# Branch and output projections of a hybrid decoder block: float32 products exchanged for three products of rounded parts and remainders

### What does this kernel compute?

```python
def hybrid_mixer(h, ...):
    ...
    y_a = gla_branch(z_gla, ...)
    y_b = rwkv7_branch(z_rwkv, ...)
    gates = jax.nn.sigmoid(z_gate.astype(jnp.float32)).astype(h.dtype)
    g_a, g_b = _split(gates, (D_MODEL, D_MODEL))
    merged = g_a * (y_a @ w_branch_a) + g_b * (y_b @ w_branch_b)
    return merged @ w_out

def reference(x, ...):
    h = rms_norm(x, norm_mix_g[l])
    x = x + hybrid_mixer(h, ...)
    h = rms_norm(x, norm_ffn_g[l])
    x = x + moe_ffn(h, ...)          # top 4 of 32 experts, clamped SwiGLU
    return rms_norm(x, norm_final_g)
```

### Which lines change?

The branch and output products are computed as three float32r matmuls each. ACT copies each weight block (four pieces of 128 x 512), `yA`, `yB` and the merged tiles to rounded parts, and DVE subtracts those to get the remainders. Each of the two engines does so in step with the tiles. The tiles are taken two by two from one branch, so that one ring block is used up at a stretch. The rounded parts lie where `w2s_1` lies later, so its load now waits until all eight squares of the output tiles are taken.

```diff
         more("vs")
     z(("vb", ITERS - 1))
     more("vb")
-    for m in range(KD):
-        z(("ba", m))
-        z(("bb", m))
+    for mm in range(KD // 2):
+        for key in ("ba", "bb"):
+            z((key, 2 * mm))
+            z((key, 2 * mm + 1))
     for m in range(4):
         for tt in range(NT):
             z(("out", m, tt))
...
         w_hi = over_next("w_hi", [P, 2, KD, 256])
         gates = sb("gates", [P, 16, T])
         gates_end = nc.sbuf_base
+        y_lo = over_next("y_lo", [P, 2, KD, T])
         yA = sb("yA", [P, KD, T])
         yB = sb("yB", [P, KD, T])
         kept_to_end = nc.sbuf_base
...
         mb("skipped_branches", [P, (kept_to_end - nc.sbuf_base) // 4])
         w1s = mb("w1s", [P, KD, 2 * FF])
         w2s = mb("w2s", [P, FF // P, D])
+        branch_hi = over_next("branch_hi", [P, 4, KD, T])
         w2s_1 = mb("w2s_1", [P, FF // P, D])
         with nc.sbuf_tensor("xsg", [P, NT, D], F32) as xsg:
             pass
...
         b_ready, gexp_ready, gprep_ready = sem("b_ready"), sem("gexp_ready"), sem("gprep_ready")
         gsq_ready, yA_ready = sem("gsq_ready"), sem("yA_ready")
         merged_ready, x1_ready, xsg_ready = sem("merged_ready"), sem("x1_ready"), sem("xsg_ready")
+        branch_hi_ready, branch_lo_ready = sem("branch_hi_ready"), sem("branch_lo_ready")
+        y_hi_ready, y_lo_ready = sem("y_hi_ready"), sem("y_lo_ready")
+        merged_hi_ready, merged_lo_ready = sem("merged_hi_ready"), sem("merged_lo_ready")
         low_rows_ready, rstd2_ready = sem("low_rows_ready"), sem("rstd2_ready")
         mask_sel, route_ready, gexpo = sem("mask_sel"), sem("route_ready"), sem("gexpo")
         mean_ready, last_sums = sem("mean_ready"), sem("last_sums")
...
 
             width = RANK if blocks[n][0] == "lr" else 256
             return w_hi[:, n % 2, :, 0:width], w_lo[:, n % WRING, :, 0:width], wring[:, n % WRING, :, 0:width]
+
+        first_branch = block_index[("wa", 0)]
+        branch_blocks = blocks[first_branch:]
+        HALF = KD // 2
+
+        def branch_parts(q):
+
+            n = first_branch + q
+            return branch_hi[:, 2 * (q % 2)], w_lo[:, n % WRING], wring[:, n % WRING]
+
+        y_parts = ((branch_hi[:, 3], y_lo[:, 0], yA), (branch_hi[:, 1], y_lo[:, 1], yB))
+        merged_lo, merged_hi = w_hi[:, 0], w_hi[:, 1]
 
         def wslot(kind, it):
             return wring[:, block_index[(kind, it)] % WRING]
...
                     sp.dma_start(w2a2[64:128, :], rwkv_a2[0]).then_inc(lora_in, 16)
                     sp.dma_start(g2[:, :], rwkv_g2[0]).then_inc(lora_in, 16)
                     sp.dma_start(gup[:, :], gla_gate_up[0]).then_inc(lora_in, 16)
+            sp.wait_ge(sumsq_ready, 3 + 8)
             for k in range(2):
                 sp.dma_start(w2d_1[:, 2 * k:2 * k + 2, :], w2v[1, :, 2 * k:2 * k + 2, :]).then_inc(w2_1_in, 16)
             sp.wait_ge(xsg_ready, 4 * NT)
...
                     await_filled(act, last_tile(*blocks[n - 2]))
                 hi, _, slot = w_parts(n)
                 act.activation(hi, slot, ACT.Copy).then_inc(w_hi_ready, 1)
+
+            def branch_split(q):
+
+                n = first_branch + q
+                act.wait_ge(w_in_ready[n % WRING], ring_count[n])
+                if q == 1:
+                    act.wait_ge(yB_ready, ITERS)
+                if q >= 2:
+                    await_filled(act, last_tile(*blocks[n - 2]))
+                hi, _, slot = branch_parts(q)
+                for k in range(0, KD, 2):
+                    act.activation(hi[:, k:k + 2, :], slot[:, k:k + 2, :], ACT.Copy).then_inc(branch_hi_ready, 1)
+
+            def y_split(which):
+
+                hi, _, y = y_parts[which]
+                for k in range(0, KD, 2):
+                    if which == 0 and k == 0:
+                        act.wait_ge(yA_ready, ITERS)
+                    if which == 1:
+                        act.wait_ge(yB_ready, k // 2 + 1)
+                    act.activation(hi[:, k:k + 2, :], y[:, k:k + 2, :], ACT.Copy).then_inc(y_hi_ready, 1)
+
+            def merged_split(m):
+
+                act.wait_ge(merged_ready, m + 1)
+                act.activation(merged_hi[:, m, :], gates[:, m, :], ACT.Copy).then_inc(merged_hi_ready, 1)
 
             rows = [
                 (R_MIXG, 8, norm_mix_g[0]), (R_W0, 8, rwkv_w0[0]), (R_A0, 8, rwkv_a0[0]), (R_KK, 8, rwkv_k_k[0]),
...
                     drains(act.activation(ys4[:, :, CH * h:CH * h + CH], view(name, 4, CH), ACT.Copy), name)
                 more("y")
                 y_root(it)
+                if not n:
+                    y_split(0)
                 more("vs")
 
             for j in range(2):
...
             for it in range(ITERS):
                 round_(it)
             y_rstd_back(ITERS - 1)
+            branch_split(0)
             for tile, _, stop in PIECES[ITERS - 1, "vb"]:
                 if stop == KD:
                     take(*tile)
+            y_split(1)
+            branch_split(1)
+            for mm in range(HALF):
+                branch_split(2 * mm + 2)
+                if mm < HALF - 1:
+                    branch_split(2 * mm + 3)
+                for m in (2 * mm, 2 * mm + 1):
+                    merged_split(m)
+            branch_split(KD + 1)
 
             def split_biases():
 
...
                 act.activation(b2f[:, :], b_raw[:, 2, :], ACT.Copy).then_inc(b_hi_ready, 1)
 
             for m in range(4):
+                if 1 <= m < 3:
+                    branch_split(KD + m + 1)
                 for tt in range(NT):
                     await_drained(act, ("out", m, tt))
-                    act.activation(gates[:, KD + 2 * m + tt, :], xs[:, tt, 256 * m:256 * m + 256], ACT.Square,
+                    act.activation(branch_hi[:, 1, 2 * m + tt, :], xs[:, tt, 256 * m:256 * m + 256], ACT.Square,
                                    accum_out=stat[:, 16 + 4 * tt + m:17 + 4 * tt + m]).then_inc(sumsq_ready, 1)
                 if m == 2:
                     split_biases()
...
             y_rstds(ITERS - 1)
 
 
-            for m in range(KD):
-                await_filled(dve, ("ba", m))
-                drains(dve.tensor_tensor(gates[:, m, :], gates[:, m, :], view(("ba", m), T), ALU.mult), ("ba", m))
-                await_filled(dve, ("bb", m))
-                drains(dve.tensor_tensor(gates[:, KD + m, :], gates[:, KD + m, :], view(("bb", m), T), ALU.mult), ("bb", m))
-                dve.tensor_tensor(gates[:, m, :], gates[:, m, :], gates[:, KD + m, :], ALU.add).then_inc(merged_ready, 1)
+            def split_branch(q):
+
+                hi, lo, slot = branch_parts(q)
+                for k in range(0, KD, 2):
+                    dve.wait_ge(branch_hi_ready, HALF * q + k // 2 + 1)
+                    dve.tensor_tensor(lo[:, k:k + 2, :], slot[:, k:k + 2, :], hi[:, k:k + 2, :].bitcast(F32),
+                                      ALU.subtract).then_inc(branch_lo_ready, 1)
+
+            def split_y(which):
+
+                hi, lo, y = y_parts[which]
+                for k in range(0, KD, 2):
+                    dve.wait_ge(y_hi_ready, HALF * which + k // 2 + 1)
+                    dve.tensor_tensor(lo[:, k:k + 2, :], y[:, k:k + 2, :], hi[:, k:k + 2, :].bitcast(F32),
+                                      ALU.subtract).then_inc(y_lo_ready, 1)
+
+            def split_merged(m):
+
+                dve.wait_ge(merged_hi_ready, m + 1)
+                dve.tensor_tensor(merged_lo[:, m, :], gates[:, m, :], merged_hi[:, m, :].bitcast(F32),
+                                  ALU.subtract).then_inc(merged_lo_ready, 1)
+
+            split_y(0)
+            split_branch(0)
+            split_y(1)
+            for mm in range(HALF):
+                split_branch(2 * mm + 1)
+                if mm:
+                    split_merged(2 * mm - 2)
+                    split_merged(2 * mm - 1)
+                for m in (2 * mm, 2 * mm + 1):
+                    await_filled(dve, ("ba", m))
+                    drains(dve.tensor_tensor(gates[:, m, :], gates[:, m, :], view(("ba", m), T), ALU.mult), ("ba", m))
+                split_branch(2 * mm + 2)
+                for m in (2 * mm, 2 * mm + 1):
+                    await_filled(dve, ("bb", m))
+                    drains(dve.tensor_tensor(gates[:, KD + m, :], gates[:, KD + m, :], view(("bb", m), T), ALU.mult),
+                           ("bb", m))
+                    dve.tensor_tensor(gates[:, m, :], gates[:, m, :], gates[:, KD + m, :], ALU.add).then_inc(merged_ready, 1)
+            split_merged(KD - 2)
+            split_merged(KD - 1)
+            split_branch(KD + 1)
             dve.wait_ge(x_in, 2 * 16)
 
             quarters = ident[:, :].rearrange("p (q e) -> p q e", e=E)
...
                                              op0=ALU.mult, op1=ALU.add).then_inc(b_lo_ready, 1)
 
             for m in range(4):
+                if 1 <= m < 3:
+                    split_branch(KD + m + 1)
                 for tt in range(NT):
                     name = ("out", m, tt)
```

(44 more changed lines are left out.)

### What does the profiler show before the change?

The page is one execution under the profiler, slowest core; times in us unless marked ns, Lnnn a source line. Parts: engine busy times, 40 slices in busy tenths (PEclk is TensorE's granted clock), DMA queues, the critical chain, the costliest instruction groups (busy, mean ns, idle before and its releaser), DMA issues.

```text
span 1463.2 us, 23497 instructions
## 1 busy us (share of the span) xinstructions
PE 1325.0 (91%) x9661; PEld 727.5 (50%) x9661; DVE 494.9 (34%) x994; ACT 317.6 (22%) x575; POOL 191.4 (13%) x169
## 2 busy tenths in 40 slices
PE   6988999999999999999988899879988899889986
PEld 5978888887788843333323333323332333323322
DVE  6657575755311322322221222222221222123222
ACT  3643656555210310101000010001000110001001
POOL 2683573712110100000000000000000000000000
PEclk8999999999999999999999999999999999999999
DMA  5531322222258979999999999999999999999993
GB/s 147 174 116 60 93 84 84 65 80 67 75 195 323 354 288 404 417 425 424 426 427 425 425 424 428 425 423 425 426 425 426 423 427 426 425 424 425 428 424 132
DMA packets 92278, 457.67 MB, mean 313 GB/s; under 512 B 7451, under 2 KB 57731, under 8 KB 59411
## 3 DMA queue, kind: packets, MB, share of 16 engines
q1 hardware_dynamic: 91984, 456.13, 77.3%
q10 hardware_dynamic: 195, 0.05, 0.0%
HBM read 455.12 MB, written 1.05 MB: 312 GB/s over the span
## 4 chain that ended last, share of the span: by engine, by line
PE 46%; DMA 42%; DVE 6%; POOL 2%; issue 2%; ACT 1%; SPq 0%; PEldq 0%; ACTq 0%; DVEq 0%
DMA w1s<-in_expert_w_dram 41%; PE pair L2155 14%; PE bank L1669 5%; PE pair L1669 5%; PE bank L2200 4%; PE pair L2036 2%; PE bank L2036 2%; POOL w_lo L690 2%; DVE mT L1326 1%; PE bank L2073 1%; PE pair L2073 1%; PE bank L2118 1%; DVE u L1148 1%; PE bank L2151 1%; PE pair L1667 1%
## 5 line engine op out<-in xcount | busy, mean ns | idle before, releaser
L2155 PE MATMUL pair<-w1s,xg 128*64 128x512 f32 x2048 | 479.7, 602 | 76.1 <-DMA w1s<-in_expert_w_dram 66.6
L2155 PEld LDWEIGHTS pair<-w1s,xg 128*64 128x64 f32 x2048 | 140.1, 137 | 354.0 <-issue 252.5
L2200 PE MATMUL bank<-w2s,actT 128*64 128x512 f32 x1024 | 227.0, 595 | 0.0
L690 POOL TENSOR_TENSOR w_lo<-wring,w_hi 128x512 fp32r<-128x512 f32 (+1 forms) x96 | 130.0, 1387 | 96.9 <-ACT w_hi L753 96.8
L1517 DVE TENSOR_SCALAR ehot<-headones,same 128x128 fp32r<-128x128 f32 x33 | 9.4, 286 | 392.0 <-PE pair L2155 391.9
L2200 PEld LDWEIGHTS bank<-w2s,actT 128*64 128x64 f32 x1024 | 70.7, 137 | 139.9 <-issue 139.9
L1013 ACT ACTIVATE work<-work 128x512 f32<-128x512 f32 x32 | 20.2, 632 | 452.1 <-DVE work L1538 452.1
L1563 DVE TENSOR_TENSOR xs<-xs,pair 128x512 f32<-128x512 f32 x124 | 79.4, 681 | 114.3 <-PE pair L2242 114.3
L1528 DVE SCALAR_TENSOR_TENSOR eo_lo<-bank,slot_gate,eo_hi 128x512 fp32r<-128x512 f32 x32 | 24.0, 750 | 192.4 <-ACT eo_hi L1022 192.4
L1022 ACT ACTIVATE eo_hi<-bank,slot_gate 128x512 fp32r<-128x512 f32 x32 | 22.0, 688 | 288.3 <-PE bank L2200 288.3
L1669 PE MATMUL bank<-hT_hi,w_lo 128*128 128x256 f32 x184 | 55.3, 300 | 3.3 <-POOL w_lo L690 3.2
(11 more groups left out here) (498 smaller groups left out, 1845.7 us busy)
## 6 DMA issues: line engine op xcount, KB each, us to landing
w1s<-in_expert_w_dram SPq DMA_DIRECT2D x128, 2048.0 KB, 25.0
w2s<-in_expert_w_dram SPq DMA_DIRECT2D x124, 1024.0 KB, 23.2
wring<-in_w_in_dram SPq DMA_DIRECT2D x29, 1024.0 KB, 5.3
wring<-in_w_in_dram SPq DMA_DIRECT2D x8, 512.0 KB, 4.6
wring<-in_w_branch_a_dram SPq DMA_DIRECT2D x4, 1024.0 KB, 7.0
wring<-in_w_branch_b_dram SPq DMA_DIRECT2D x4, 1024.0 KB, 5.3
wring<-in_w_out_dram SPq DMA_DIRECT2D x4, 1024.0 KB, 7.9
w2s<-in_expert_w_dram SPq DMA_DIRECT2D x2, 2048.0 KB, 20.7
```

The lines of the kernel that those rows point to most:

```text
L690: pool.tensor_tensor(lo[:, k:k + 2, :], slot[:, k:k + 2, :], hi[:, k:k + 2, :].bitcast(F32), ALU.subtract).then_inc(w_lo_ready, 1)
L2155: last = pe.matmul(banks[1 + j // 2][64 * (j % 2):64 * (j % 2) + 64, :], x[:, k, :], w1s[:, k, 512 * j:512 * j + 512], start=False, stop=( ...
L2200: last = pe.matmul(banks[5][64 * dh:64 * dh + 64, :], actT[:, 2 * q + b, 64 * half:64 * half + 64], w2[:, f, 512 * dh:512 * dh + 512], sta ...
```

### How fast was the old version?

| what | value |
|---|---|
| time, median of three runs | 1465.87 us |
| profiled execution: its own time, its span | 1465.42 us, 1463.2 us |
| granted TensorE clock, mean | 0.985 |
| PE busy | 1325.0 us, 91% |
| DVE, ACT, POOL busy | 494.9, 317.6, 191.4 us |
| DMA | 457.67 MB, mean 313 GB/s |
| chain that ended last | PE 46%, DMA 42%, DVE 6% |
| loads `w2s_1` | 2 of 2048 KB, 20.7 us from issue to landing |
| ring loads of the branch and output weights | 12 of 1024 KB, medians 5.3 to 7.9 us to landing |

### What was expected?

TensorE was taken to set the pace where the change acts, the experts to be bound by their stream. 1465.9 - 13.6 (shorter tiles) + 2 (1 us start, 1 us ring stalls) = 1454 us, 8 in 10 between 1449 and 1460.

### What happened to the run time?

Faster: a run takes 0.64% less time than it did.

The changed kernel takes 1457.94 us (median of six runs, 1454.21 to 1459.92) against 1465.52 us for the kernel before on the same chip: a ratio of 0.9936, 95% interval [0.9922, 0.995], so 7.6 us or 0.6% faster. The profiled execution took 1455.88 us, its span is 1453.7 us.

The account below looks back on a forecast made before the run.

Parts of the forecast that it names:

- Shorter products: Branch and output products: 3.46 us per float32 tile becomes 2.89, 0.57 us less for each of 24 tiles, 13.6 us in all.
- ACT and DVE keep up: Per weight block, ACT copies take about 1.9 us and DVE an estimated 4.5 us, against 5.8 us of matmuls.
- 1 us at the start: Rounding yA sits ahead of ACT's last normalization, rounding yB behind the last gate tile; 1 us added.
- a hidden hand-over at the seam between branch and output products: Matmuls on the first merged tiles can hide the longer hand-over, previously 0.9 us of waiting; nothing added.
- 1 us of stalls on the ring of weight blocks: Ring gets each block within 11.5 us instead of 14, sharing its queue; 1 us added, mostly before the last output block.
- 4 MB of the second expert's `w2` moved behind the output products at no cost: The w2s_1 load needs about 10 us and finds a DMA hole of some 10 us before the expert stream.
- An earlier start moves the whole expert stream: Experts are bound by their stream, which starts when the first expert's matmuls free a slab; no separate size given.

### Why was the prediction right about the gain and 4 us too high on its size?

**Main cause.** The changed kernel is 7.6 us faster because its products take about 15 us less, and not more than that because 8.8 us of it were lost again, nearly all to the fourth output weight block, which came too late: TensorE stood still for 5.4 us at 480 us and then worked 5.7 us at half clock (granted clock 0.50). The block was queued behind 2 MB of expert weights that are not needed until much later. With only those 2 MB put behind it, the kernel took 1450.56 us instead of 1457.94, and the block landed 10.3 us after its issue instead of 14.7, though it was issued at almost the same time.

**Shorter products: right, and 1.5 us too small.** The prediction took 0.57 us off each of 24 tiles, 13.6 us in all. Two branch tiles take 5.65 us, as one ring block is issued for every two; seven such intervals lie between these issues of the changed kernel:

```profile
420.69 0.37 SPq L568 DMA_DIRECT2D wring<-in_w_branch_b_dram  x1
...
460.27 0.37 SPq L568 DMA_DIRECT2D wring<-in_w_out_dram  x1
```

So a tile takes 2.83 us instead of 3.46: 0.63 us off each, 15.1 us for 24.

**ACT and DVE keep up: right in the branch stage.** DVE was held to need an estimated 4.5 us of each 5.8; it was busy 33.4 of 45 us, 4.2 per block, and PE had no idle time in the branch stage.

**1 us at the start, a hidden hand-over at the seam between branch and output products: each 1 us too high.** The rounding of the first operands was to cost 1 us at the start. It cost nothing: from the start of the last gate tiles to the first branch product it is 7.1 us in both kernels. At the seam the prediction left the old wait in the sum; its 1.0 us is gone.

**1 us of stalls on the ring of weight blocks: the step that failed.** The prediction held that the blocks would come in time but for 1 us, "mostly before the last output block". The block was the right one and the size was wrong: the waits were 5.4 + 0.3 + 0.2 = 5.9 us, and the half clock behind them cost an estimated 5.7 / 2 = 2.85 us, 8.8 us in all. The prediction had compared average rates, 208 to 408 GB/s against 425. That reading holds for the slices from 430 to 495 us only: from 415 to 430 us they show 35 to 142 GB/s, and the one from 495 to 500 us, in which this block landed, 423.

What decided was one block. In the kernel before it was issued at 482.4 us, landed 13.9 us later, at 496.3, and its first matmul ran at 496.45: a slack of 0.1 to 0.2 us. Counted from the last gate tiles, TensorE wanted the block 14.1 us sooner in the changed kernel (at 479.8 us, where its wait of 5.4 us began). The block was issued 10.2 us sooner, as its slot came free sooner, and landed only 9.3 us sooner (at 484.45 us). The missing 4.8 us, less the slack, are the lateness; to them come 0.8 us from the landing to the first matmul (485.25 us), in which ACT makes the first rounded part, a step that the float32 kernel did not have. Together that is the wait of 5.4 us. From 460 to 485 us the DMA engines were full, and 2 MB of expert weights and the bias loads stood ahead of the block. What the prediction left out altogether is the price of a wait in clock.

The sum with measured terms: 15.1 + 1.0 - 5.9 - 2.85 = 7.35 us, against 7.2 us in the stage and 7.6 us in the time. That the forecast of 1454 us missed by no more than 4 us is in part luck: the stalls were put 7.8 us too low, and the tiles, the start and the seam together 3.5 us too unfavourably.

**4 MB of the second expert's `w2` moved behind the output products at no cost: right.** With that load alone moved, the kernel before took 1465.1 us against 1465.19, a ratio of 1.0 [0.9989, 1.0012].

**An earlier start moves the whole expert stream: right.** The first matmul on expert weights came 9.7 us earlier in the profiled execution, and its span was 9.5 us shorter. With the 2 MB put behind the fourth block, the stage from the last gate tiles to the experts became 13.8 us shorter than before and the time 14.6.

**What the output products brought.** With the output products left in float32 the changed kernel took 1456.3 us, no worse than the 1457.94 of the whole change. With the 2 MB out of the way, they were worth some 3 us (1453.96 against 1450.56 us, 3.0 us in the stage). So as the change stands its gain is that of the branch products.

**The transfers in the order of issue.** The packets of the changed kernel, counted by size in stretches of 2 us, show each load in its turn (the commonest sizes; 1 KB: ring, 16 KB: `w1`, 8 KB: `w2`, 2 KB: biases):

```
from us   packets (mean ns each)                     GB/s
467.0     1 KB: 664 (51)                             348
469.0     1 KB: 166 (51), 8 KB: 83 (325)             425
471.0     8 KB: 101 (314)                            414
473.0     8 KB: 70 (331), 2 KB: 88 (107)             377
475.0     2 KB: 174 (171), 8 KB: 3                   191
477.0     2 KB: 113 (164), 1 KB: 191 (80)            214
479.0     1 KB: 525 (63), 2 KB: 9                    286
481.0     1 KB: 288 (54), 8 KB: 59 (325)             389
483.0     8 KB: 102 (315), 1 KB: 20                  428
```

The biases, issued from 461.8 us on, are moved only from about 474 us on, and the fourth output block only behind them. The Trainium skill (DMA: Bandwidth & Descriptors, section "Queues, rings and completion order") states that each DMA engine consumes its descriptors in the order of their ring; these packets agree.

Open stays how much of the lateness the bias loads bear. They stand ahead of the block too, with 0.75 MB that takes from about 474 to 480 us at half the rate of the rest, as long as the 2 MB of slabs ahead of them (about 469 to 475 us); putting them elsewhere was not tried. Their issues also hold the block's own issue back: its slot was free at about 466 us, and it was issued at 469.7.

### What carries over to other kernels?

Before shortening the work between two loads, note for each load behind it when it landed and when its first reader ran: a slack near zero says that the saving turns into a wait, except for what the load itself comes sooner (here 9.3 of 14.1 us), whatever the average rate of the DMA engines. Add to the landing what a new step between it and the first matmul takes. Then look at what stands ahead of that load in the order of issue, and put what is needed later behind it. Count a wait of TensorE of this size (5.4 us) with the stretch at half clock that follows it, here an estimated half as much again. Moving one load can make another late: with the 2 MB moved, the third block cost a wait of 1.9 us that was not there before.

### What did the runs show of the hardware that was not expected?

- A wait of 5.4 us left the granted clock at 0.50 while TensorE worked the next 5.7 us (an estimated 2.85 us lost); waits of 2.5 us (output products in float32) and 1.9 us (2 MB moved) left it at 1.00.
- The bias loads (0.75 MB in rows of 2 KB, each to 32 partitions) held the DMA engines at 191 to 214 GB/s with packets of 2 KB that took 164 to 171 ns, while packets of 1 KB took 51 ns each and the engines moved 348 GB/s on ring blocks. Why was not tried.
